# Expert rows gated per slot and scatter-added onto the residual in DRAM; both combine passes removed

**Profile.** The page is one execution under the profiler, slowest core; times in us unless marked ns, Lnnn a source line. Parts: engine busy times, 40 slices in busy tenths (PEclk is TensorE's granted clock), DMA queues, the critical chain, the costliest instruction groups (busy, mean ns, idle before and its releaser), DMA issues. The chain is left out here.

```text
span 1772.8 us, 21734 instructions
## 1 busy us (share of the span) xinstructions
PE 1509.0 (85%) x7021; PEld 1139.5 (64%) x7021; DVE 1049.6 (59%) x1535; ACT 781.1 (44%) x1343; POOL 362.5 (20%) x415
## 2 busy tenths in 40 slices
PE   5997994899998869876999999957974699999981
PEld 4796654799998758643766766723662566766750
DVE  4551892477776733243677777639345677677654
ACT  4234852355655741123655555512122355555530
POOL 2000001211211000111333443411010233443430
PEclk9998996999999989997999999976997799999995
DMA  5000003101000040266699999938032499999957
GB/s 194 30 21 0 1 1 94 37 1 36 1 1 1 1 190 1 100 278 232 246 364 356 361 356 350 358 136 356 1 121 109 173 357 350 357 367 362 353 210 290
DMA packets 87617, 316.95 MB, mean 179 GB/s; under 512 B 23105, under 2 KB 41195, under 8 KB 60408
## 3 DMA queue, kind: packets, MB, share of 16 engines
q1 hardware_dynamic: 64793, 265.65, 39.6%
q0 software_dynamic: 19296, 33.60, 5.0%
q10 hardware_dynamic: 3456, 16.78, 2.3%
HBM read 298.13 MB, written 54.53 MB: 199 GB/s over the span
## 5 line engine op out<-in xcount | busy, mean ns | idle before, releaser
L88 DVE TENSOR_TENSOR w_lo_e<-w_raw,w_hi_e 128x2048 fp32r<-128x2048 f32 x128 | 292.5, 2293 | 105.5 <-ACT w_hi_e L1690 105.4
L1690 ACT ACTIVATE w_hi_e<-w_raw 128x2048 fp32r<-128x2048 f32 x124 | 237.3, 1921 | 59.2 <-DMA w_raw<-in_expert_w 58.2
L1653 PE MATMUL ps<-w,hiddenT_e 128*128 128x512 f32 x512 | 235.9, 604 | 8.5 <-DVE hiddenT_e L1737 8.5
L1673 PE MATMUL ps<-w_hi_e,xT_hi_e 128*128 128x512 f32 x512 | 206.6, 404 | 0.0
L1673 PE MATMUL ps<-w_hi_e,xT_lo_e 128*128 128x512 f32 x512 | 200.7, 392 | 0.0
L1673 PE MATMUL ps<-w_lo_e,xT_hi_e 128*128 128x512 f32 x512 | 200.3, 391 | 0.0
L1653 PEld LDWEIGHTS ps<-w,hiddenT_e 128*128 128x128 f32 x512 | 98.8, 193 | 109.0 <-issue 104.2
L88 DVE TENSOR_TENSOR xT_lo_e<-ps,xT_hi_e 128x512 fp32r<-128x512 f32 x132 | 85.1, 686 | 87.5 <-ACT xT_hi_e L1696 87.5
L1598 POOL DMA_INDIRECT y_rows<-y_block_e,scatter_rows x64 | 64.9, 1014 | 351.0 <-DVE y_block_e L1742 316.6
L1701 ACT ACTIVATE y_block_e<-ps 128x512 f32<-128x512 f32 x64 | 38.2, 598 | 194.5 <-PE ps L1653 194.5
L888 PE MATMUL ps<-w_qkv_hi,hT_mix_hi 128*128 128x384 f32 x256 | 91.8, 359 | 26.8 <-DVE w_qkv_lo L88 26.8
(11 more groups left out here) (327 smaller groups left out, 2908.2 us busy)
## 6 DMA issues: line engine op xcount, KB each, us to landing
w_raw<-in_expert_w SPq DMA_DIRECT2D x128, 1024.0 KB, 14.0
w<-in_expert_w SPq DMA_DIRECT2D x64, 1024.0 KB, 8.8
h_rows<-h_ffn SPq DMA_DIRECT2D x16, 512.0 KB, 15.1
y_by_token_mix<-y_rows SPq DMA_DIRECT2D x8, 1024.0 KB, 12.4
w_fourier_dft<-fourier_rows SPq DMA_DIRECT2D x4, 2048.0 KB, 25.1
y_by_token<-y_rows ACTq DMA_DIRECT2D x8, 1024.0 KB, 10.1
w_qkv_raw<-in_w_in SPq DMA_DIRECT2D x12, 512.0 KB, 5.4
w_ssd_raw<-in_w_in SPq DMA_DIRECT2D x5, 1024.0 KB, 5.6
```

The costliest lines, as they stand in the source:

```text
L88: return e.tensor_tensor(out=out, in0=a, in1=b, op=op)
L1653: last = nc.tensor.matmul(g.ps[:, 5 + half, :], hT[:, j, :], w2s[:, s, j, half * HALF:(half + 1) * HALF], start=j == 0, stop=j == 1)
L1673: last = nc.tensor.matmul(g.ps[:, s, :], a[:, s, j, :], b[s][:, :, j, :], start=j == 0 and n == 0, stop=j == KT - 1 and n == 2)
L1690: nc.scalar.activation(wh[s][:, n, :, :], raw[:, s, n, :, :], ACT.Copy).then_inc(whr, 1)
```

**Timings so far.**

- time, median of 3 runs (lowest, highest): 1773.6 us (1772.02, 1777.04)
- profiled execution, own time: 1774.64 us
- profiled execution, span: 1772.8 us
- busy PE / DVE / ACT / POOL: 1509.0 / 1049.6 / 781.1 / 362.5 us
- HBM read / written: 298.13 / 54.53 MB
- mean DMA rate: 199 GB/s

**Task.**

```python
def expert_dispatch(xf, expert_idx, gates, w1, w3, w2):     # 2 of 32 experts per token
    # assignments sorted by expert, padded to blocks of 128 rows
    def run_block(args):
        xblk, e = args
        hid = jax.nn.silu(xblk @ w1[e]) * (xblk @ w3[e])
        return hid @ w2[e]
    yb = lax.map(run_block, (xb, block_expert)).reshape(p_rows, d)
    y_assign = yb[dest] * sg[:, None].astype(yb.dtype)
    return jnp.zeros((t, d), yb.dtype).at[st].add(y_assign)

def reference(...):
    for l in range(DEPTH):                                   # DEPTH = 2
        h = rmsnorm(x, norm_mix[l])
        x = x + (diff_ssd_mixer(h, ...) if l % 2 == 0 else fourier_mixer(h, w_fourier[i]))
        h = rmsnorm(x, norm_ffn[l])
        x = x + hier_moe(h, ...)                             # router, then expert_dispatch
    return x
```

**Modification.** The router also builds `slot_gate`, the gate of each slot, by 16 more fp32 matmuls of the gated one-hots, and stores x to DRAM (`rows`: `x_rows` in layer 0, the output in layer 1). In `experts` the copies of the result out of PSUM scale by the slot's gate, and the scatter goes to the token's row with `compute_op=ALU.add`. Two blocks can hold the same token, so each scatter waits for the end of the one before it. `combine` is gone; `combine_fourier` becomes `norm_fourier`, which reloads x (512 KB a tile) in place of loading y (1 MB a tile), and its squares on ACT no longer share a buffer with the folds.

```diff
--- route
+            for t in range(T):
+                sp.dma_start(e.rows[t * P:(t + 1) * P, :], g.x[:, t, :]).then_inc(e.x_stored, 16)
...
+            def gates():
+                pe.wait_ge(gor, 1)
+                for m in range(2 * T):
+                    last = nc.tensor.matmul(g.ps[:, 7, 0:SLOT_BLOCKS], hq[:, m, :].bitcast(F32), hbf[:, m, :], start=m == 0, stop=m == 2 * T - 1)
+                last.then_inc(gtr, 1)
+
+            if fw is None:
+                gates()
             if fw is not None:
                 for u in range(5, 2 * GROUPS_F):
                     fourier_unit(u)
                     fourier_rest(u - 1)
+                    if u == 5:
+                        gates()
...
             V.tensor_scalar(g.slot_x[:], g.slot_y[:], 1, None, ALU.arith_shift_right).then_inc(e.routed, 1)
+            tt(V, hbf[:], hbf[:], g.gates[:].rearrange("p k t -> p (k t)").unsqueeze(2).to_broadcast([P, M, SLOT_BLOCKS]), ALU.mult).then_inc(gor, 1)
+            dve.wait_ge(gtr, 1)
+            V.tensor_copy(g.slot_gate[:], g.ps[:, 7, 0:SLOT_BLOCKS]).then_inc(e.gated, 1)
             dve.wait_ge(e.routed, 1)
+            dve.wait_ge(e.gated, 1)
--- experts, POOL
-            def scatter_y(k, s, turn):
+            def scatter_y(k, s, turn, before):
                 wait(pool, yst[s], 16 * turn)
                 pool.sem_inc(seen, 1)
-                nc.gpsimd.tensor_copy(iy[:, s:s + 1], g.slot_y[:, bass.ds(k, 1)]).then_inc(iyr, 1)
+                nc.gpsimd.tensor_copy(iy[:, s:s + 1], g.slot_x[:, bass.ds(k, 1)]).then_inc(iyr, 1)
                 pool.wait_ge(yea, k + 1)
                 pool.wait_ge(yed, k + 1)
                 pool.wait_ge(iyr, k + 1)
+                wait(pool, yst[1 - s], 16 * before)
                 pool.sem_inc(seen, 1)
-                pool.indirect_dma_start(out=g.y_rows[:, :], out_offset=bass.IndirectOffsetOnAxis(ap=iy[:, s:s + 1], axis=0),
+                pool.indirect_dma_start(out=e.rows[:, :], out_offset=bass.IndirectOffsetOnAxis(ap=iy[:, s:s + 1], axis=0),
                                         in_=yb[:, s, :], in_offset=None,
-                                        bounds_check=2 * SEQ - 1, oob_is_err=False).then_inc(yst[s], 16)
+                                        bounds_check=SEQ - 1, oob_is_err=False, compute_op=ALU.add).then_inc(yst[s], 16)
+
+            def gate_y(k, s):
+                nc.gpsimd.tensor_copy(gy[:, s:s + 1], g.slot_gate[:, bass.ds(k, 1)]).then_inc(gyr, 1)
...
+            pool.wait_ge(e.gated, 1)
+            gate_y(0, 0)
+            gate_y(1, 1)
+            pool.wait_ge(e.x_stored, 16 * T)
             def step(i, s, m):
                 k = 2 * i + s
                 gather_x(k + 3, 1 - s, i + 1 + s)
                 if not (isinstance(k, int) and k == 0):
-                    scatter_y(k - 1, 1 - s, i - 1 + s)
+                    scatter_y(k - 1, 1 - s, i - 1 + s, i)
+                    gate_y(k + 1, 1 - s)
--- experts, ACT and DVE
+                act.wait_ge(gyr, k + 1)
-                nc.scalar.activation(yb[:, s, 0:HALF], g.ps[:, 5, :], ACT.Copy).then_inc(yea, 1)
+                nc.scalar.activation(yb[:, s, 0:HALF], g.ps[:, 5, :], ACT.Copy, scale=gy[:, s:s + 1]).then_inc(yea, 1)
...
+                dve.wait_ge(gyr, k + 1)
-                nc.vector.tensor_copy(yb[:, s, HALF:], g.ps[:, 6, :]).then_inc(yed, 1)
+                nc.vector.tensor_scalar(yb[:, s, HALF:], g.ps[:, 6, :], gy[:, s:s + 1], None, ALU.mult).then_inc(yed, 1)
--- combine (layer 1): removed whole
--- combine_fourier, now norm_fourier
-            for n, t in enumerate(tiles[:BUF]):
-                sp.dma_start(yg[:, n, :, :], yv[t]).then_inc(gt[n], 16)
+            for n, t in enumerate(tiles):
+                sp.dma_start(g.x[:, t, :], g.x_rows[t * P:(t + 1) * P, :]).then_inc(xl[n], 16)
...
-            for n in range(BUF, T):
-                sp.wait_ge(ad, n - BUF + 1)
-                sp.dma_start(yg[:, n % BUF, :, :], yv[tiles[n]]).then_inc(gt[n % BUF], 16)
...
-                    nc.scalar.activation(hb[:, n % 2, :], g.x[:, tiles[n], :], ACT.Square, accum_out=ss[:, n:n + 1]).then_inc(sq, 1)
+                    nc.scalar.activation(junk[:], g.x[:, tiles[n], :], ACT.Square, accum_out=ss[:, n:n + 1]).then_inc(sq, 1)
...
-                    for k in range(2):
-                        ins = V.scalar_tensor_tensor(out=g.x[:, t, :], in0=yg[:, n % BUF, k, :], scalar=g.gates[:, k, t:t + 1], in1=g.x[:, t, :],
-                                                     op0=ALU.mult, op1=ALU.add)
```

More of the change, by code:

```diff
@@ L1258, in route @@
         ohr, tbr = g.sem(f"onehots_ready_{layer}"), g.sem(f"slot_choices_ready_{layer}")
+        gor, gtr = g.sem(f"gate_onehots_ready_{layer}"), g.sem(f"slot_gates_placed_{layer}")
         cuts = [0, 32, 64, 72, 72 + SLOT_BLOCKS, 72 + SLOT_BLOCKS + P, 72 + SLOT_BLOCKS + P + EXPERTS]
@@ L1469, in expert_weights @@
     e.w2l = [g.sem(f"w2_loaded{s}_{layer}") for s in range(2)]
+    e.rows = g.x_rows if layer == 0 else io["out"]
+    e.x_stored, e.gated = g.sem(f"x_stored_{layer}"), g.sem(f"slot_gates_ready_{layer}")
     e.x0, e.routed, e.done = g.sem(f"x_block_cleared_{layer}"), g.sem(f"routed_{layer}"), g.sem(f"experts_done_{layer}")
@@ L1497, in experts @@
         sg, hid, hT = sb("silu", [P, 2, HID]), sb("hidden", [P, 2, HID]), sb("hiddenT", [P, 2, P])
-        yb = sb("y_block", [P, 2, D])
+        yb, gy = sb("y_block", [P, 2, D]), sb("y_gates", [P, 2])
+        gyr = g.sem(f"y_gates_ready_{layer}")
         xl = [g.sem(f"x_block_loaded{s}_{layer}") for s in range(2)]
@@ L1614, in step @@
                 if not (isinstance(k, int) and k == 0):
-                    scatter_y(k - 1, 1 - s, i - 1 + s)
+                    scatter_y(k - 1, 1 - s, i - 1 + s, i)
+                    gate_y(k + 1, 1 - s)
             def finish(m):
-                scatter_y(2 * m + 1, 1, m)
+                scatter_y(2 * m + 1, 1, m, m + 1)
                 for s in range(2):
@@ L1769, in experts @@
         p.sync, p.gpsimd, p.tensor, p.scalar, p.vector = on_sync, on_gpsimd, on_tensor, on_scalar, on_vector
[L1770 to L1793, removed]
-                for k in range(2):
-                    ins = nc.vector.scalar_tensor_tensor(out=g.x[:, t, :], in0=yg[:, t % BUF, k, :], scalar=g.gates[:, k, t:t + 1], in1=g.x[:, t, :],
-                                                         op0=ALU.mult, op1=ALU.add)
[L1797 to L1807, removed]
         return p
@@ L1849, in prepare, with norm_fourier @@
         G.tensor_scalar(self.nident[:], self.g.ident[:], -1.0, None, ALU.mult).then_inc(self.ready, 1)
-def combine_fourier(nc, g, layer, done):
+def norm_fourier(nc, g, layer, done):
     io = g.io
     NG = GROUPS_F
-    BUF = 4
     S0 = 32
@@ L1872, in combine_fourier @@
         sbr = lambda n, s: ctx.enter_context(nc.sbuf_tensor(n, s, F32R))
-        base = -(-nc.sbuf_base // 32) * 32
-        yg = sb("y_by_token_mix1", [P, BUF, 2, D])
-        vt, ut = (nc.alloc_sbuf_tensor_at(n, [P, 2, NG, HALF], F32R, offset=base + i * 16 * D) for i, n in enumerate(("cos_part", "sin_part")))
+        vt, ut = sbr("cos_part", [P, 2, NG, HALF]), sbr("sin_part", [P, 2, NG, HALF])
+        junk = sb("squares_mix1", [P, D])
         w = sbr("w_fourier_dft", [P, 2, 2, NG, D])
@@ L1889, in combine_fourier @@
         zs = sb("cos_512_128", [SPECIAL, 1])
-        gt = [g.sem(f"y_by_token_loaded{s}_mix1") for s in range(BUF)]
+        xl = [g.sem(f"x_loaded{n}_mix1") for n in range(T)]
         gl, tl, wl, wsl = g.sem("gain_loaded_mix1"), g.sem("dft_tokens_loaded"), g.sem("w_fourier_dft_loaded"), g.sem("w_fourier_128_loaded")
-        ds, ad, sq, rr = g.sem("dve_fourier_step"), g.sem("combined_mix1"), g.sem("sumsq_ready_mix1"), g.sem("rstd_ready_mix1")
+        sq, rr = g.sem("sumsq_ready_mix1"), g.sem("rstd_ready_mix1")
         rst = g.sem("rstd_step_mix1")
@@ L1898, in combine_fourier @@
         xr, yr, xa, ya, zw = g.sem("x_part_ready"), g.sem("y_part_ready"), g.sem("x_part_added"), g.sem("y_part_added"), g.sem("mirror0_written")
-        yv = g.y_rows.rearrange("(t p k) n -> t p k n", p=P, k=2)
         tiles = [t for a in range(4) for t in (a, 4 + a)]
@@ L1907, in on_sync @@
             sp.wait_ge(done, 1)
-            for n, t in enumerate(tiles[:BUF]):
-                sp.dma_start(yg[:, n, :, :], yv[t]).then_inc(gt[n], 16)
+            for n, t in enumerate(tiles):
+                sp.dma_start(g.x[:, t, :], g.x_rows[t * P:(t + 1) * P, :]).then_inc(xl[n], 16)
                 if n == 0:
                     sp.dma_start(gb[:], io["norm_mix"][1].partition_broadcast(P)).then_inc(gl, 16)
-            sp.dma_start(alt[:], io["c_alternating"]).then_inc(tl, 16)
-            sp.dma_start(ct[:], io["c_cos_tokens"].rearrange("(a p) n -> p a n", p=P)).then_inc(tl, 16)
-            sp.dma_start(st[:], io["c_sin_tokens"].rearrange("(a p) n -> p a n", p=P)).then_inc(tl, 16)
-            for n in range(BUF, T):
-                sp.wait_ge(ad, n - BUF + 1)
```

(37 more changed lines are left out.)

**Predicted.** PE was taken to set the pace of the expert stages, only just, beside DMA at 0.92. The terms -44 + 3 + 4 + 16 = -21 us gave 1752 us, 8 times in 10 between 1727 and 1810.

**Effect.** Run time went up by 1.6%.

| | before | after |
|---|---|---|
| time, median (lowest, highest) | 1773.42 us (1772.02, 1777.04) | 1803.12 us (1801.34, 1805.10) |
| profiled execution, own time and span | 1774.64, 1772.8 us | 1804.38, 1802.6 us |
| HBM read / written | 298.13 / 54.53 MB | 285.55 / 58.72 MB |

The changed kernel is slower: the ratio to the kernel before is 1.0165, with a 95% interval of 1.0149 to 1.0182.

A forecast was written before the change was run, and what follows sets the result against it.

The forecast's parts named there:

- The failed step: Expert blocks: each adding scatter also reads 256 KB; PE hides part of 0.7 us, leaving 0.25 us over 64 blocks, 16 us.
- The rival: Expert blocks: scatters waiting for one another set a period near 11.2 us, about 1807 us; slower overall was given 0.31.
- The tail of layer 1: End of layer 1: the combine pass after the last scatter, about 1738 to 1772.8 us, goes for certain, saving 35 us.
- slower last scatter: End of each layer's experts: the last scatter takes longer, costing about 2 us in each layer.
- Layer 0: First norm after layer 0's experts: x loaded ready-made at half the bytes brings the first pair's scaling 9 us earlier.
- The router's stores and gate matmuls: Router of both layers: x stores and gate matmuls, mostly beside other work, cost about 3 us together.

**Why the prediction was wrong.**

The prediction was 1752 us, 21 us faster; the change made the kernel 29.7 us slower, 1803.12 against 1773.42 us (ratio 1.0165, 1.0149 to 1.0182). The main cause is the queue time of the accumulating scatter, in expert stages whose DMA queues were already full. With plain scatters in its place and everything else of the change kept, the kernel took 1741.4 us (ordered) or 1743.7 us (not ordered); with adding scatters it took 1803.1 or 1805.9. So the accumulate costs 62 us over 64 blocks, 0.97 us a block, against about 30 us that the rest of the change wins.

- **The failed step: the accumulate costs 0.25 us a block, 16 us in all.** The prediction took the 256 KB that each adding scatter must read as 7% more traffic, worth 0.7 us in a block bound by DMA, and let PE hide most of it. The blocks came to +56.3 us: the period from one scatter to the next was 10.30 us (the prediction read 10.1) and is 11.21. The size of the traffic was near: the indirect transfers' queue time rose from 1.36 to 1.99 us a block when plain scatters became adding ones, 0.63 us. The hiding was wrong. PE was busy 59.4 of 60 us, but the DMA share of 0.92 beside it was not 8% of room. When the plain scatter was simply issued twice, with no accumulate, 0.68 us of queue time lengthened the period by 1.02 us (10.34 to 11.36) and the time by 68.7 us. The period grew by about 1.5 times the queue time added, in both cases, and the mean share fell to 0.88 or 0.89. The single packets of the traces suggest why 0.92 was full. A scatter alone on the queues kept 8 engines busy, not 16, and in the expert stage of the kernel before at least 8 were busy in 99.7% of the time, while those beyond the eighth were busy 0.82 of it. Time added to the rows then weighs up to twice on the engines that set the pace.
- **The rival named the right time for the wrong reason.** It said that each scatter's wait for the one before would set the period and give 1807 us. The trace of layer 0 looks like that: POOL waited 150.9 us in 250 for the scatter before. In layer 1 the period was the same, yet ACT waited 36.1 us in 220 for weights. And without the order, the kernel with adding scatters took 1805.9 us. The order alone, put into the kernel before, took 1774.84 us (ratio 1.0007, 0.9996 to 1.0017). And with the chain and the adding scatter kept but 512 KB of w2 less loaded for each block, the kernel took 1761.4 us. The chain was where the time was spent waiting, and full queues were what made it long; without the chain the same time was spent on late weights (landing 17.7 us after their issue instead of 14.4). That the rival's 1807 us came within 4 us of the time is luck, since its chain taken away gave nothing back.
- **The tail of layer 1, forecast at -35 with a slower last scatter of +2, came to -25.0 us.** From the start of the last scatter to the end it was 38.07 us and is 13.06. The last scatter alone lands in 6.2 us instead of 3.2, and about 6.8 us follow its landing; with a plain last scatter there are also 6.8 (10.0 from its start, 3.2 to its landing). The prediction had counted no time behind the landing. What fills it no row shows.
- **Layer 0, forecast at -9 us, gave -7.4.** From VectorE's first instruction behind the experts to the first product with `w_fourier_dft` it was 72.7 us (1185.51 to 1258.21) and is 65.3 (1218.38 to 1283.70). The slower last scatter of that layer, forecast at +2, gave +2.6 (3.5 to 6.1 us up to that first instruction).
- **The router's stores and gate matmuls, forecast at +3 us, gave +3.4:** 2.8 us in layer 0, 0.6 in layer 1. The stores of 4 MB lie in a stretch where the queues are otherwise nearly idle: in the kernel before, the DMA share was 0.14 from 777 to 790 us and 0.01 from 1350 to 1370 us.

The terms add up: +2.8 us (first router), +27.5 (blocks of layer 0), -4.3 (from there to the first scatter of layer 1), +28.8 (blocks of layer 1) and -25.0 (tail) give +29.8 us of span. All but the blocks would have been a gain of 26.5 us.

On the order itself, the Trainium skill's page "DMA: Bandwidth & Descriptors", under "Rules for kernel authors", says that nothing holds the bytes between an accumulate's read and its write, and that one has to wait for the earlier DMA's semaphore. The change does that; no run here shows what happens without it on shared rows, since the unordered runs wrote to rows of their own. That the wait is cheap here is measured: put in alone it moved the time by +0.7, -2.3 and -2.8 us on three kernels.

The queues moved 353 to 360 GB/s in the experts before the change. The same page of the Trainium skill gives, under "Specifications", about 358 GB/s as the HBM limit of one core, and by that the stage was full as it stood. The rates of this stage agree, but others do not: loads of the Fourier stage of the kernel before ran at 413 GB/s for 30 us (1205 to 1235 us), and with every plain scatter issued twice the queues moved only 342 GB/s while the period was 1.02 us longer. A weight packet of 8 KB took 0.34 us in both of these kernels' expert stages. So a limit in bytes does not explain the loss, while a half of the engines without room fits it.

An estimate from these rows: count the queue time of the weights once and that of the indirect transfers 1.6 times (chosen to fit; 2 would be all rows on one half of the engines). That gives 10.3 us a block for the kernel before, 10.4 plain, 11.2 adding with or without the order, and 11.3 plain twice, against measured periods in layer 0 of 10.31, 10.35, 11.20 and 11.29, and 11.32.

What stays open: which engines carry the rows, since no run spread them over all 16; and what the 18 to 20 us are that remained when half of each w2 load was left out. The same estimate gives 10.6 us a block there (10.47 measured in layer 0), so the queues alone could be behind them; the order is the other candidate, and no run tells the two apart.

**What to carry to other kernels.**

Before moving a reduction into the DMA, read the DMA share of the stage that it moves into: here 25 us of tail were won and 56 us lost in stages that stood at 0.92. A mean share below 1 is not room: it can stand for a part of the 16 engines that is busy all the time. Price an accumulating scatter of 4 KB rows as a plain scatter issued twice, and add queue time to a stage at 0.92 at no discount for a busy PE. When a trace shows a new wait for a DMA, take the wait away and also take load away before blaming it: here only the second brought time back (41.7 us, against nothing).

**What the runs showed of the hardware.**

- The last scatter runs with the queues otherwise empty. Adding, it landed in 6.2 us, and its 144 packets took 9.8% of the 16 engines' time in 16.6 us, 1.6 us; the first row below is from the changed kernel, 1786 to 1802.6 us. Plain, it landed in 3.2 us, and 144 packets took 4.5% of 13 us, 0.6 us, in the plain kernel without order, 1728 to 1741 us (second fence). That is 2.8 times the queue time at 0.24 against 0.22 MB. Under load the difference is smaller: 0.63 us a block against 1.0 for the last scatter.

```profile
q0 software_dynamic: 144, 0.24, 9.8%
```

```profile
q0 software_dynamic: 144, 0.22, 4.5%
```

- The profile's bytes don't count the destination's read: q0 moved 11.24 MB in 22 blocks with the adding scatter and 12.54 MB in 24 with the plain one, 0.51 and 0.52 MB a block. The whole kernel's HBM count leaves it out too: it fell by 12.6 MB, which is the 16.8 MB of expert rows no longer loaded less the 4.2 MB of x loaded again, and 64 blocks of 256 KB would have added another 16.8. The share of the queue shows the accumulate, the MB don't.
- POOL's instruction for the adding scatter takes 1.6 us without the order instead of 1.0. In the changed kernel it takes 1.6 to 3.7 us, 1.9 in the mean, and with half of w2 2.4. Without the order POOL waits anyway; with it this time is part of the chain, and no run shows what it costs.
- Mean DMA shares of 0.88 and 0.92 both went with queues that held the blocks back or were about to, at 11.3 and 10.3 us a block. A scatter of 59 rows of 4 KB, alone on the queues, had 8 packets under way at a time; a row took 0.16 us plain and mostly 0.33 us adding.
